# A two-layer encoder trunk on eight cores: the first DFT factor behind the second dz chunk, and four residual buffers

### What is the reference?

```python
def even_layer(x, ...):                        # layer 0
    p = einsum('bsd,de->bse', rmsnorm(x, g), w_in)        # 1024 -> 6144
    a_h, a_b, a_c, a_z, b_v, b_z = split(p)
    y_a = short_conv_mixer(a_h, a_b, a_c, conv_w) * silu(a_z)
    y_b = multiscale_pool_mixer(b_v, pool_w, pool_scale) * silu(b_z)
    return x + einsum('bse,ed->bsd', concat([y_a, y_b]), w_out)

def odd_layer(x, ...):                         # layer 1
    p = einsum('bsd,de->bse', rmsnorm(x, g), w_in)        # 1024 -> 5120
    c_u, c_v, c_z, d_f, d_z = split(p)
    y_c = chunked_sgu(c_u, c_v, sgu_norm_g, sgu_ws, sgu_bs) * silu(c_z)
    y_d = fourier_mixer(d_f, fnet_w) * silu(d_z)          # real 2-D DFT over positions and channels
    return x + einsum('bse,ed->bsd', concat([y_c, y_d]), w_out)
```

### What does the change do?

In phase 2 the `fa` matmuls and their tiles move behind the second dz chunk, with ScalarE's evictions of them; GpSimd's store of T then comes behind the store of G. The last block keeps the old place. In phase 1 there are four xr buffers in place of three, one for each of a block's four row tiles. All four loads of a block are issued behind the four stores and the weight casts of the block before. T2 no longer has memory of its own and lies in the pooling buffers PA and PB.

```diff
--- before.py
+++ after.py
@@ -174,11 +174,11 @@
             YT = sbt(ph, "YT", [128, 16, 512], BF16)
             T1 = sbt(ph, "T1", [128, 2, 512], F32)
             poolw = T1[:].rearrange("p b t -> p (b t)").bitcast(BF16)
-            T2 = [sbt(ph, "T2_%d" % i, [128, 512], F32) for i in range(2)]
             PA = sbt(ph, "PA0", [128, 528], F32)
             PB = sbt(ph, "PB0", [128, 528], F32)
+            T2 = [PA[:, 0:512], PB[:, 0:512]]
             e8 = sbt(ph, "e8", [128, 8], F32)
-            xr = [sbt(ph, "xr%d" % i, [128, D], F32) for i in range(3)]
+            xr = [sbt(ph, "xr%d" % i, [128, D], F32) for i in range(4)]
 
             const_in = sem("l0_const_in")
             ident_in = sem("l0_ident_in")
@@ -203,8 +203,8 @@
             pd_done = sem("l0_pd_done")
             wT_in = sems("l0_wT_in", 2)
             out_q = sem("l0_out_q")
-            xr_in = sems("l0_xr_in", 3)
-            x1_out = sems("l0_x1_out", 3)
+            xr_in = sems("l0_xr_in", 4)
+            x1_out = sems("l0_x1_out", 4)
             chain0 = sem("l0_chain")
 
 
@@ -305,17 +305,13 @@
                     return (ring_cast[w % NRING], 16 * ncast(w))
                 return (ring_loaded[w % NRING], 16 * (w // NRING + 1 - nth(w)))
 
-            def xr_of(i, r):
-                k = i * 4 + r
-                return k % 3, k // 3
-
             with nc.Block() as block:
                 @block.sync
                 def _(e):
                     def load_x(i):
                         if i >= NU:
-                            for k in range(4 * (i - NU) + 1, 4 * (i - NU) + 4):
-                                e.wait_ge(x1_out[k % 3], 16 * (k // 3 + 1))
+                            for r in range(4):
+                                e.wait_ge(x1_out[r], 16 * (i - NU + 1))
                         if i > NU + 2:
                             e.wait_ge(h_done, 4 * (i - 1))
                         elif i == NU + 2:
@@ -616,11 +612,11 @@
                         for ck in range(8):
                             b = ck % 2
                             e.wait_ge(t1_done, 8 * j + ck + 1)
-                            e.scalar_tensor_tensor(out=T2[b][:], in0=Ue[p][:, ck, 1:513], scalar=convw[:, ck * 3 + 1:ck * 3 + 2],
+                            e.scalar_tensor_tensor(out=T2[b], in0=Ue[p][:, ck, 1:513], scalar=convw[:, ck * 3 + 1:ck * 3 + 2],
                                                    in1=T1[:, b, :], op0=ALU.mult, op1=ALU.add).then_inc(*ch.up())
                             e.wait_ge(*ch.now())
                             e.scalar_tensor_tensor(out=T1[:, b, :], in0=Ue[p][:, ck, 2:514], scalar=convw[:, ck * 3 + 2:ck * 3 + 3],
-                                                   in1=T2[b][:], op0=ALU.mult, op1=ALU.add).then_inc(*ch.up())
+                                                   in1=T2[b], op0=ALU.mult, op1=ALU.add).then_inc(*ch.up())
                             e.wait_ge(*ch.now())
                             e.tensor_tensor(out=YT[:, ck, :], in0=T1[:, b, :], in1=GAl[p][:, ck, :], op=ALU.mult
                                             ).then_inc(conv_done, 1)
@@ -708,12 +704,11 @@
                             j = i - 1
                             for m in range(8):
                                 r, hf = m // 2, m % 2
-                                b, n = xr_of(j, r)
                                 if hf == 0:
-                                    e.wait_ge(xr_in[b], 16 * (n + 1))
+                                    e.wait_ge(xr_in[r], 16 * (j + 1))
                                 e.wait_ge(*full("out", j, m))
-                                e.tensor_tensor(out=xr[b][:, hf * 512:(hf + 1) * 512], in0=bank("out", j, m)[:],
-                                                in1=xr[b][:, hf * 512:(hf + 1) * 512], op=ALU.add
+                                e.tensor_tensor(out=xr[r][:, hf * 512:(hf + 1) * 512], in0=bank("out", j, m)[:],
+                                                in1=xr[r][:, hf * 512:(hf + 1) * 512], op=ALU.add
                                                 ).then_inc(*drained("out", j, m))
                     clear(NU + 5)
                     for b in range(NU + 2, NB2):
@@ -752,13 +747,14 @@
                         if k < 2:
                             e.dma_start(out=wT[k], in_=wbvT_d[k * 512:(k + 1) * 512, :].rearrange("(k p) d -> p k d", p=128)
                                         ).then_inc(wT_in[k], 16)
-                    def load_xr(k):
-                        if k >= 3:
-                            e.wait_ge(x1_out[k % 3], 16 * (k // 3))
-                        e.dma_start(out=xr[k % 3][:], in_=x_d[k * 128:(k + 1) * 128, :]).then_inc(xr_in[k % 3], 16)
-
-                    for k in range(2):
-                        load_xr(k)
+                    def load_xr(j, r):
+                        k = 4 * j + r
+                        if j:
+                            e.wait_ge(x1_out[r], 16 * j)
+                        e.dma_start(out=xr[r][:], in_=x_d[k * 128:(k + 1) * 128, :]).then_inc(xr_in[r], 16)
+
+                    for r in range(4):
+                        load_xr(0, r)
                     def store_df(b):
                         f, fsem, n = fs_of(b)
                         e.wait_ge(*evd("df", b, 3))
@@ -776,15 +772,16 @@
                         for r in range(4):
                             k = 4 * j + r
                             e.wait_ge(*evd("out", j, 2 * r + 1))
-                            e.dma_start(out=X1[k * 128:(k + 1) * 128, :], in_=xr[k % 3][:]).then_inc(x1_out[k % 3], 16)
-                            if k + 2 < 4 * NU:
-                                load_xr(k + 2)
+                            e.dma_start(out=X1[k * 128:(k + 1) * 128, :], in_=xr[r][:]).then_inc(x1_out[r], 16)
                         for dr, sr, psem in pieces[NP * j:NP * (j + 1)]:
                             e.dma_start(out=dr, in_=sr).then_inc(psem, 16)
+                        if j + 1 < NU:
+                            for r in range(4):
+                                load_xr(j + 1, r)
                     for b in range(NU + 2, NB2):
                         store_df(b)
-                    for b in range(3):
-                        e.wait_ge(x1_out[b], 16 * len(range(b, 4 * NU, 3)))
+                    for r in range(4):
+                        e.wait_ge(x1_out[r], 16 * NU)
                     e.wait_ge(wo1_out, 16 * 10)
                     e.wait_ge(f_out[0], 64 * 2)
                     for k in range(2):
@@ -837,6 +834,12 @@
             chain1 = sem("l1_chain")
 
             CHUNKS = (("cv", 2), ("cv", 3), ("cz", 4), ("cu", 0), ("cz", 5), ("cu", 1), ("dz", 8), ("dz", 9))
+
+
+            def fa_after(i):
+
+                return 8 if i == NU - 1 else 9
+
             order, loads = [], []
             Fv = F1.rearrange("(a b) c -> a b c", b=NB)
             Tv = Tscr.rearrange("q (b c) -> q b c", b=NB)
@@ -846,7 +849,7 @@
                         order.extend(("sg", i, ck) for ck in range(8))
                     order.extend((kind, i, c % 2 * 4 + m) for m in range(4))
                     loads.append((i, c, (kind, i, c % 2 * 4 + 3)))
-                    if kind == "dz" and c == 8:
+                    if c == fa_after(i):
                         order.extend(("fa", i, bl, cb) for bl in range(4) for cb in range(2))
                 order.extend(("oc", i, m) for m in range(8))
             number(order)
@@ -992,7 +995,7 @@
                                 e.wait_ge(*full(*key))
                                 e.activation(out=GS[:, r, half * 512:(half + 1) * 512], in_=bank(*key)[:], func=AF.Silu
                                              ).then_inc(*drained(*key))
-                            if half == 0:
+                            if 8 + half == fa_after(i):
                                 if i >= 2:
                                     e.wait_ge(ts_out[i % 2], 16 * (i // 2))
                                 for bl in range(4):
@@ -1068,11 +1071,18 @@
                     e.dma_start(out=MAb[:], in_=MA_d).then_inc(ma_in, 16)
                     for i in range(NU):
                         t0 = i * 512
-                        e.wait_ge(*evd("fa", i, 3, 0))
-                        e.wait_ge(*evd("fa", i, 3, 1))
-                        e.dma_start(out=Tv[:, i * 4:(i + 1) * 4, :], in_=TS[i % 2][:]).then_inc(ts_out[i % 2], 16)
+
+                        def store_t():
+                            e.wait_ge(*evd("fa", i, 3, 0))
+                            e.wait_ge(*evd("fa", i, 3, 1))
+                            e.dma_start(out=Tv[:, i * 4:(i + 1) * 4, :], in_=TS[i % 2][:]).then_inc(ts_out[i % 2], 16)
+
+                        if fa_after(i) == 8:
+                            store_t()
                         e.wait_ge(*evd("dz", i, 7))
                         e.dma_start(out=G[t0:t0 + 512, :].rearrange("(r p) d -> p r d", p=128), in_=GS[:]).then_inc(g_out, 16)
+                        if fa_after(i) == 9:
```

(1 more changed line is left out.)

### What does the profiler show before the change?

How to read it: one execution, slowest core, us unless ns; L and a number is a source line. 1 busy time by engine, 2 the same in 40 slices (tenths; PEclk the granted TensorE clock), 3 DMA queues, 4 the chain that set the end, 5 groups by cost and what they waited for, 6 DMA issues and landing times. The chain is left out here.

```text
span 3950.0 us, 56861 instructions; the slowest of 8 cores (3916.6 to 3950.0 us)
## 1 busy us (share of the span) xinstructions
PE 3688.6 (93%) x18728; PEld 1742.8 (44%) x18728; DVE 2030.9 (51%) x3961; ACT 1279.3 (32%) x2805; POOL 283.1 (7%) x467
## 2 busy tenths in 40 slices
PE   6799999999999999999789799999999999979997
PEld 3344444444444444444345344444444444445453
DVE  2266565556666555566666244344344344326666
ACT  3223322222332322223356222323332232244442
POOL 1000000000000000000112100000000000001112
PEclk9999999999999999999899899999999999989998
DMA  9987777776777776667566576766776776497885
GB/s 211 243 216 203 221 221 226 204 211 206 204 221 224 224 221 198 214 176 242 176 235 255 182 257 202 244 225 202 246 225 199 235 243 208 158 247 198 250 229 167
DMA packets 499627, 856.09 MB, mean 217 GB/s; under 512 B 21008, under 2 KB 361232, under 8 KB 490000
## 3 DMA queue, kind: packets, MB, share of 16 engines
q1 hardware_dynamic: 434208, 633.54, 53.2%
q0 software_dynamic: 65136, 218.92, 19.8%
HBM read 702.17 MB, written 201.36 MB: 229 GB/s over the span
## 5 line engine op out<-in xcount | busy, mean ns | idle before, releaser
L406 PE MATMUL bk<-s_hT,s_ring 128*128 128x512 bf16 x6144 | 1347.9, 382 | 52.5 <-DMA s_ring<-w_in 18.2
L406 PEld LDWEIGHTS bk<-s_hT,s_ring 128*128 128x128 bf16 x6144 | 602.3, 98 | 794.7 <-issue 85.4
L920 PE MATMUL bk<-s_ringb,s_hTb 128*128 128x512 bf16 x2048 | 454.4, 382 | 28.3 <-DMA s_ringb<-wb_in 28.3
L445 PE MATMUL bk<-s_ring,s_YT 128*128 128x512 bf16 x2048 | 448.0, 381 | 11.7 <-DVE s_YT L666 11.7
L917 PE MATMUL bk<-s_hTb,s_ringb 128*128 128x512 bf16 x2048 | 444.6, 379 | 0.0
L920 PEld LDWEIGHTS bk<-s_ringb,s_hTb 128*128 128x128 bf16 x2048 | 200.9, 98 | 270.4 <-issue 35.9
L445 PEld LDWEIGHTS bk<-s_ring,s_YT 128*128 128x128 bf16 x2048 | 200.3, 98 | 252.9 <-issue 16.3
L917 PEld LDWEIGHTS bk<-s_hTb,s_ringb 128*128 128x128 bf16 x2048 | 200.4, 98 | 241.7
L498 ACT ACTIVATE s_Ue<-bk 128x512 bf16<-128x512 f32 x128 | 77.0, 602 | 562.8 <-PE bk L406 562.8
L1061 DVE TENSOR_TENSOR s_x1ps<-bk,s_xnb 128x512 f32<-128x512 f32 x128 | 85.4, 689 | 307.4 <-PE bk L957 168.1
L715 DVE TENSOR_TENSOR s_xr<-bk,s_xr 128x512 f32<-128x512 f32 x128 | 85.2, 689 | 288.0 <-DMA s_xr<-x 198.4
(11 more groups left out here) (140 smaller groups left out, 3976.9 us busy)
## 6 DMA issues: line engine op xcount, KB each, us to landing
s_ring<-wb_in SPq DMA_DIRECT2D x180, 1024.0 KB, 11.0
s_ringb<-wb_in SPq DMA_DIRECT2D x128, 1024.0 KB, 8.8
s_ring<-wb_out SPq DMA_DIRECT2D x60, 1024.0 KB, 5.4
s_xn<-x SPq DMA_DIRECT2D x16, 2048.0 KB
s_xr<-x POOLq DMA_DIRECT2D x64, 512.0 KB, 8.7
X<-s_xr POOLq DMA_DIRECT2D x64, 512.0 KB, 7.6
s_xnb<-X SPq DMA_DIRECT2D x16, 2048.0 KB, 12.8
X1P<-s_x1ps POOLq DMA_DIRECT2D x64, 512.0 KB, 8.3
```

The costliest lines, as they stand in the source:

```text
L406: ins = e.matmul(out=bank(*key)[:], lhsT=sv[:, k, ec * 128:(ec + 1) * 128], rhs=hT[i % 2][:, k, :], start=(k == 0), stop=(k == 7))
L445: ins = e.matmul(out=bank("out", j, m)[:], lhsT=YT[:, 4 * q + ek, r * 128:(r + 1) * 128], rhs=sv[:, ek, hf * 512:(hf + 1) * 512], start=(q ...
L920: ins = e.matmul(out=bank(*key)[:], lhsT=h[:, k, m * 128:(m + 1) * 128], rhs=sv[:, k, :], start=(k == 0), stop=(k == 7))
```

### How fast was the old version?

| | |
|---|---|
| measured, 3 runs | 3944.77 us median (3943.02 to 3944.88) |
| the profiled execution | 3951.54 us; span of its slowest core 3950.0 us |
| spans of the eight cores | 3916.6 to 3950.0 us |
| granted TensorE clock | 0.978 to 0.981 of full speed |
| TensorE matmuls busy | 3688.6 us (93%) |
| VectorE / ScalarE / GpSimd busy | 2030.9 (51%) / 1279.3 (32%) / 283.1 us (7%) |
| DMA | 856.09 MB, 217 GB/s on average |

### Did it help?

The kernel now needs 1.2% less time.

The changed kernel takes 3900.9 us in the median where the kernel before takes 3943.9 us; the ratio of the two is 0.9878, with a 95% interval of 0.9846 to 0.991, so about 48 us less. On another chip, for the experiments, the ratio was 0.985 (0.9819 to 0.9881), about 59 us less.

A forecast was written before the change was run, and what follows sets the result against it. The prediction took TensorE, busy 93% of the span, to bound the kernel. Its terms, 33 (first factor) + 12 (in-projection) + 26 (seam) - 4 (T store) = 67 us less, gave 3878 us, between 3862 and 3902 us.

The forecast's parts named there:

- The first factor: Layer 1: first-factor matmuls behind the second dz chunk lose their 35.0 us wait, except the last block's share; 33 us gained.
- The in-projection: Layer 0: residual loads no longer queue behind the same block's stores; of 13.1 us of TensorE waits, 12 us counted as gained.
- The seam: Before the layer-1 projection: 22.5 us of waits go and the YT wait shrinks by about 4; 26 us gained.
- the wait for YT: Seam: VectorE comes at least 13.3 us sooner, TensorE 9.7 us sooner, so this 11.7 us wait shrinks by about 4.
- The T store: Layer 1: moved among the G and x1 stores, it delays by 4.2 us, up to 1.4 us per block; 4 us lost.
- The feared slowdown to 3952 us: Layer 1: T store holds x1 stores back 8 us in 15 blocks, costing 78 us against 71 gained; slower given 0.02.

### Why was the prediction right in direction and range, and which terms missed?

The prediction was 3878 us (3862 to 3902), 67 us less than before; measured were 3900.9 us at a ratio of 0.9878, and 0.985 on a second chip, so 48 to 59 us less. The range held the time close to its upper edge. That the sum came so near is in part luck: in the stages where the forecast placed its terms the cores gained 42.6 + 31.1 - 1.9 = 71.8 us in the mean, with three terms too small by 9.6, 5.1 and 4 us and one too large by 13.9. The first and the last stage took 8.4 us of that back. The gain comes from two waits of TensorE that the change removes: a bank order that made it wait for VectorE in each block of layer 1 (42.6 us), and residual loads queued behind stores at the seam between the layers (31.1 us). With the bank order alone the kernel took 0.9908 of the time before, with the residual buffers alone 0.9941, and together 0.985.

**The first factor: right mechanism, too small a size (forecast 33 us, measured 42.6).** The forecast took the 35.0 us for which TensorE waited in front of these eight matmuls as the gain. They used banks that VectorE was still emptying; behind the second dz chunk they find banks that ScalarE has emptied, and the dz chunk comes to each gating bank late enough. What the 35.0 us of waits did not hold: cut up by the waits the eight matmuls take 0.74 + 0.38 + 1.24 = 2.36 us, and 1.89 us in one run, so a block lost 75.2 - 72.6 = 2.6 us and not 2.2; and in one or two blocks per core the short gaps brought the granted clock from 2.4 to 1.2 GHz for a moment. In core 5 before, the five first-factor matmuls after the second gap took 2.07 us where they take 1.24 us in other blocks, and the 32 after them 7.97 us where they take 7.07: 1.7 us more, with TensorE busy throughout. The granted clock of that stretch (columns: start and end, length, TensorE busy, granted clock, DMA share, GB/s):

```profile
2300.00:2340.00 40.00, 40.00 (x180) 0.96 0.77 243
```

**The in-projection: this step failed (forecast 12 us gained, measured 1.9 us lost).** The prediction took TensorE's waits behind VectorE's waits for residual rows, 13.1 us in the slowest core, as time to be had. They were 9.2 us in the mean of the cores, and they went, but the waits for weights rose by 9.5 us, from 18.2 to 27.7. Cause: GpSimd issues its transfers in program order. With three buffers its loads waited for stores, and so held back the weight casts that stand behind them. Core 5, before and after:

```profile
277.12 7.07 PE L406 MATMUL bk<-s_hT,s_ring 128*128 128x512 bf16 x32
285.27 3.61 PE L406 MATMUL bk<-s_hT,s_ring 128*128 128x512 bf16 x16 [1.08 <-DVE s_xr L715]
291.11 9.18 PE L406 MATMUL bk<-s_hT,s_ring 128*128 128x512 bf16 x34 [2.23 <-DVE s_xr L715]
...
295.85 1.17 POOL L783 DMA_DIRECT2D wb_in<-w_in  x2
```

```profile
266.91 20.88 PE L402 MATMUL bk<-s_hT,s_ring 128*128 128x512 bf16 x96
...
268.93 1.03 POOL L777 DMA_DIRECT2D wb_in<-w_in  x2
...
299.02 1.44 PE L402 MATMUL bk<-s_hT,s_ring 128*128 128x512 bf16 x3 [11.22 <-DMA s_ring<-wb_in]
```

Before, the casts went out 18.7 us behind the first matmul of the third in-projection block and VectorE's waits cost 3.3 us there; after, they went out 2.0 us behind it, among four stores, four loads and the ring's own transfers, and TensorE waited 11.2 us for its fourth chunk. With only the four loads held back about 70 us the kernel took 0.977 of the time before (against 0.985 on the same chip); with only the casts held back it took 3844 us on a third chip, where the kernel before took 3959, and the third block fell from 126.7 to 114.4 us, the next seven from 801.0 to 789.2. Those casts at the head of a block, beside the stores, the loads and the ring's transfers, are the shown cause of the missing gain; how much of it the kernel before would have given with its casts held back and nothing else was not run. The Trainium skill's page "DMA: Bandwidth & Descriptors", section "Queues, rings and completion order", says that each DMA engine takes turns between the queues that have work, packet by packet. The trace agrees: on core 4, from 296 to 302 us, 403 ring packets went beside 353 packets of stores and loads, and from 284 to 294 us 109 beside 56 cast packets and 31 others, about one for one both times. A cast packet takes 2472 ns and a ring packet 46 ns, so such turns leave the ring little: over 268 to 312 us its queue held 49.0% of the engines' time, and 69.9% with the casts away.

**The seam: right, and more than forecast (26 us forecast, 31.1 measured).** With a buffer for each row tile the residual loads wait for no store of their own block, so VectorE empties the output banks in time. The two waits of 22.5 us went. The 4 us that the wait for YT, VectorE's last tiles of the mixers, was to give did not come: as a mean over the cores it was 11.2 us and is 12.2. Counted from the loop's last transposes in core 4, VectorE is there 19.2 us sooner, and TensorE 20.8 us sooner and not 9.7, since it lost less on its way too: 2.5 us of waits for VectorE's normalised rows, and matmuls at half clock behind the first gap. In place of the 4 us came matmuls at full clock. From 1850 to 2010 us of core 4, before and after:

```profile
1850.00:2010.00 160.00, 121.63 (x619) 0.87 0.57 191
```

```profile
1850.00:2010.00 160.00, 146.26 (x826) 0.96 0.70 245
```

Before, the first 32 matmuls of a projection after the 12.5 us gap took 8.76 us against 7.07 us at full clock.

**The T store: more delay than forecast, and more slack (forecast 4 us lost, measured 0.5 us in one core).** The forecast was that the store of T, moved in among the others, holds back the x1 stores behind it, for which VectorE has to wait before it can empty the next banks of the out-projection. The slack is the time between that moment and the one at which TensorE wants the bank. The store does land later, 14.0 us in the median where it took 4.2 us, and VectorE waits longer for the x1 stores. In core 0 from 2200 to 3400 us, before and after (total us, times, longest):

```profile
DVE s_x1ps L1061 <- DMA X1P<-s_x1ps: 121.7, 28, 8.7
```

```profile
DVE s_x1ps L1064 <- DMA X1P<-s_x1ps: 155.9, 19, 11.1
```

This uses up slack and little else. The prediction read a slack of 2.8 us in one block of core 5. Over all blocks the median slack of a core was 3.0 to 6.4 us before (mean of the cores 5.1) and is 1.5 to 5.1 us after (mean 2.6), and in all eight cores TensorE waits for these adds once, for 0.5 us. In one block of core 0 after the change VectorE had bank five of the out-projection empty at 2510.0 us and TensorE wanted it at 2504.76 + 6.9 = 2511.7, a slack of 1.7 us.

```profile
2504.76 13.98 PE L923 MATMUL bk<-s_ringb,s_hTb 128*128 128x512 bf16 x63
2509.36 2.58 DVE L1064 TENSOR_TENSOR s_x1ps<-bk,s_xnb 128x512 f32<-128x512 f32 x4 [10.54 <-DMA X1P<-s_x1ps]
```

The feared slowdown to 3952 us needed x1 stores held back by 8 us a block; the slack shrank by 2.5. How much of that is the T store's doing stays open: these waits of VectorE were 113 us in the mean of the cores before and 151 after, but 123 with the bank order alone, which moves the store too, and 127 with the buffers alone, which leave it in its place.

**The slowest core.** The mean of the cores' spans fell more than the metric: the stage changes add up to 63 us, the spans of the slowest cores differ by 3950.0 - 3895.4 = 54.6. In the profiled execution cores 0 and 1 had a granted clock of 0.8125 near the end, and the last part of core 0, from its last second-factor matmul on, took 117.5 us instead of 103.0; core 1 took 117.3, and all others 102.8 to 103.2. On the second chip three executions without such a pair took 3890.8 to 3893.5 us and one whose slowest core was in such a pair 3909.9 us. The kernel before shows such pairs too (3975 us with a pair at 0.972 on a third chip, 3959 to 3961 without). So it moves single runs by 10 to 20 us with or without the change, and the missing gain of the in-projection is another matter.

### What carries over to other kernels?

- A wait that a change removes is worth its time only if nothing else is due just behind it. Look at what the waiting queue had behind the wait: here the stall of the residual loads had kept heavy casts out of the way of the weights.
- Bulk transfers without a deadline belong where the loads with a deadline are quiet. Two casts moved by some 70 us within a block of 112 us brought the time to 0.97 of that before, where it was 0.985 (on another chip), more than the new buffers alone (0.9941).
- When PSUM banks go round in one order, put a short burst of matmuls behind work whose banks a fast engine empties. A gap of 1 us costs more than it shows: two of them a block were 2.2 us of waits and cost 2.6, and now and then 1.7 us more at half clock.

### What did the runs show of the hardware?

A pair of cores can run for a while at a third level of the granted clock, 0.8125, while the others of the die stay at full speed. In the profiled execution of the change cores 0 and 1 had it for 126 and 111 us near the end, cores 2 and 3 for some 280 us from the start, the other four not at all. Core 0 and core 4 from 3740 to 3820 us, both busy:

```profile
3740.00:3820.00 80.00, 78.60 (x386) 0.80 0.62 180
```

```profile
3740.00:3820.00 80.00, 78.50 (x448) 0.98 0.70 210
```

The Trainium skill's page "TensorE: Matmul & The Clock Gate", section "Seeing it yourself", has this level of 13/16 as a limit for a whole die whose cores run dense matmuls, held as long as the load lasts. These traces differ: all eight cores ran matmuls for over 90% of the time, most of it at full clock, and the level came and went for single pairs, with the other pair of the die at 1.0.

Transfers that convert float32 to bf16 from HBM to HBM go in packets of 20480 bytes at 2472 ns each, a third of the rate per byte of the kernel's plain loads and stores (4096 bytes in 159 ns), and the transfers beside them all but stop: 109 ring packets went in 10 us, where 1100 went in 4 us before.
